# Neighbourhood attention's bias and mask as one host-gathered tile per unit, in a three-branch encoder on eight cores

**Profile.** How to read it: one execution, slowest core, us unless ns; L and a number is a source line. 1 busy time by engine, 2 the same in 40 slices (tenths; PEclk the granted TensorE clock), 3 DMA queues, 4 the chain that set the end, 5 groups by cost and what they waited for, 6 DMA issues and landing times. The chain is left out here.

```text
span 957.9 us, 14606 instructions; the slowest of 8 cores (939.2 to 957.9 us)
## 1 busy us (share of the span) xinstructions
PE 861.5 (90%) x5458; PEld 831.5 (87%) x5458; DVE 554.4 (58%) x996; ACT 413.5 (43%) x798; POOL 258.0 (27%) x126
## 2 busy tenths in 40 slices
PE   2899995989999988889689999888998999899996
PEld 1899995989999988879578888778998999799986
DVE  2686210105889889996576666136872455574631
ACT  4464101014444444433455666324554555775330
POOL 2010201111221222231354444220001222356662
PEclk9999998989999999998889999986887889999998
DMA  6463229131433534438993661199826422234453
GB/s 167 155 198 92 92 43 95 56 103 51 150 105 119 151 107 153 133 106 252 270 242 78 143 167 60 45 216 224 217 66 179 130 67 68 72 94 118 134 170 116
DMA packets 79084, 124.62 MB, mean 130 GB/s; under 512 B 14503, under 2 KB 59175, under 8 KB 77607
## 3 DMA queue, kind: packets, MB, share of 16 engines
q1 hardware_dynamic: 75703, 111.63, 44.5%
q10 hardware_dynamic: 3312, 12.06, 4.3%
HBM read 98.05 MB, written 25.61 MB: 129 GB/s over the span
## 5 line engine op out<-in xcount | busy, mean ns | idle before, releaser
L954 POOL TENSOR_TENSOR keep_turns<-keep_x,keep_turns 128x1024 fp32r<-128x1024 f32 (+1 forms) x43 | 89.0, 2072 | 191.4 <-ACT keep_turns L947 191.3
L596 DVE RECIPROCAL qk_qk<-qk_qk 128x384 f32<-128x384 f32 (+3 forms) x47 | 113.6, 2416 | 20.4 <-ACT qk_qk L553 20.4
L445 POOL TENSOR_TENSOR early_lo<-keep_x,early_hi 128x1024 fp32r<-128x1024 f32 x17 | 41.1, 2419 | 149.2 <-ACT early_hi L441 149.2
L318 DVE COPY val_v_out<-val_acc 128x256 f32<-128x256 f32 (+1 forms) x51 | 20.8, 409 | 98.8 <-PE val_acc L400 78.1
L634 PE MATMUL qk_acc<-keep_turns,early_hi 128*128 128x416 f32 (+1 forms) x176 | 60.4, 343 | 10.3 <-DVE qk_qk L598 5.5
L553 ACT ACTIVATE qk_qk<-qk_side,keep_eps 128x384 f32<-128x384 f32 (+3 forms) x47 | 26.4, 562 | 95.4 <-DVE qk_qk_lo L606 95.4
L745 POOL TENSOR_TENSOR aa_prob<-aa_prob,aa_stat 128x2048 f32<-128x2048 f32 x12 | 43.2, 3601 | 79.6 <-DVE aa_stat L796 79.6
L635 PE MATMUL qk_acc<-early_kv_lo,early_hi 128*128 128x416 f32 (+1 forms) x176 | 59.4, 337 | 0.0
L636 PE MATMUL qk_acc<-keep_turns,early_lo 128*128 128x416 f32 (+1 forms) x176 | 59.4, 337 | 0.0
L887 PE MATMUL aa_o_ps<-aa_turned,aa_v 128*128 128x128 f32 x384 | 51.5, 279 | 4.7 <-ACT keep_o_a L819 4.7
L887 PEld LDWEIGHTS aa_o_ps<-aa_turned,aa_v 128*128 128x128 f32 x384 | 49.7, 194 | 6.7 <-issue 6.0
(11 more groups left out here) (219 smaller groups left out, 2685.2 us busy)
## 6 DMA issues: line engine op xcount, KB each, us to landing
keep_x<-in_w_qk SPq DMA_DIRECT2D x25, 512.0 KB, 4.3
keep_turns<-q SPq DMA_DIRECT2D x96, 96.0 KB, 6.0
keep_turns<-k_a SPq DMA_DIRECT2D x16, 512.0 KB, 7.8
keep_x<-in_w_mrg ACTq DMA_DIRECT2D x15, 512.0 KB, 4.1
grid_raw<-rpb_pad SPq DMA_DIRECT2D x48, 160.0 KB, 4.8
keep_x<-in_x SPq DMA_DIRECT2D x12, 512.0 KB, 4.0
keep_x<-in_w_mrg SPq DMA_DIRECT2D x12, 512.0 KB, 4.5
v_a<-val_v_out SPq DMA_DIRECT2D x32, 128.0 KB, 3.1
```

Of the source, the lines that this page charges most:

```text
L445: pool_e.tensor_tensor(w_lo[n % n_w], w_raw[n % 2], w_hi[n % n_w].bitcast(F32), ALU.subtract).then_inc(w_low, 1)
L596: dve.reciprocal(r[:, 0:w], r[:, 0:w]).then_inc(inv_ready, 1)
L954: pool_e.tensor_tensor(w_lo[j % n][:, 0:ks, :], raw[j % n][:, 0:ks, :], w_hi[j % n][:, 0:ks, :].bitcast(F32), ALU.subtract).then_inc(w_low, 1)
```

**Timings so far.**

- median of 2 runs: 957.47 us (955.15 to 959.8)
- the profiled execution: 959.74 us
- its spans, core by core: 947.6, 939.3, 949.7, 957.9, 942.7, 949.2, 944.9, 939.2 us
- their granted clock, 1 is full: 0.960, 0.963, 0.937, 0.937, 0.967, 0.964, 0.963, 0.968
- busy, core 3: PE 861.5 us (90%), PEld 831.5, DVE 554.4 (58%), ACT 413.5, POOL 258.0
- moved, core 3: 79084 packets, 124.62 MB, 14503 of them under 512 B
- the value stage on core 3 ends: about 206 us
- the grid stage on core 3: about 621 to 724 us

**Reference program.**

```
h = rms_norm(x, norm_g);  p = h @ w_in            # split into q, k, v, z of A, B, C and gates ga, gb, gc
A: 4 heads, differential attention over all keys, ALiBi
B: 8 heads, neighbourhood attention on a grid 64 tokens wide
C: 8 heads on 2 kv heads, sliding window of 128, ALiBi, a sink logit
m = sum of sigmoid(g) * ((o * silu(z)) @ w_proj)  over A, B, C;   y = x + m @ w_out
```

```
s[i, j] = q . k[rs + i, cs + j] / 8 + rpb[head, rs + i - r + 7, cs + j - c + 15]
p = softmax over the 128 pairs (i, j);   o = sum p * v
```

**Patch.** The host gathers bias and mask: for each unit one tile of 128 x 640, `rpb[head, row difference, column difference]` where the pair is in the neighbourhood and -1e30 elsewhere, 24 of them (`bias_b`).

- In the value stage `rpb`, `padded`, the four transposes, `bias_cols`, its copy, the store to `rpb_pad` and their semaphores go. One small load and two steps on DVE go with them.
- In the grid stage `raw`, `mask` and L1229 go. A unit's tile is read by one transfer of 128 rows of 2560 B into a ring of five: three of the buffers lie in `near`, where the mask was, two are new. Tiles 0 to 2 are read near the end of attention A, where the mask was read. Tiles 3 and 4 are read in the stage without a wait, and tile u from 5 on once `masked` counts u - 4, so when L1076 of unit u - 5 is done. `before` only waits for the unit's tile.

```diff
             def load_small():
                 sp.wait_ge(h_ready, SLOTS)
-                sp.dma_start(rpb, t["rpb"].rearrange("(p n) c -> p n c", n=BIAS_FOLD)).then_inc(loaded, 16)
...
             for n in range(2, len(passes) + 1):
-                if n == 3:
-
-                    sp.wait_ge(bias_ready, 1)
-                    sp.dma_start(t["rpb_pad"].rearrange("g c e -> c g e"), bias_cols.rearrange("c (g e) -> c g e", e=GRID_ROWS)
-                                 ).then_inc(bias_stored, 16)
...
-            sp.wait_ge(bias_stored, 16)
...
-                step(dve.memset(padded, 0.0))
...
-                dve.wait_ge(made, 1)
-                step(dve.tensor_copy(padded[:, :, middle:middle + BIAS_COLS], rpb))
...
                 if j == ends[1]:
-                    dve.wait_ge(bias_turned, 1)
-                    dve.tensor_copy(bias_cols.rearrange("c (p n) -> c n p", n=BIAS_FOLD), bank[0][0][:, :, 0:rows]
-                                    ).then_inc(bias_ready, 1)
...
-                if j == ends[1] - 2:
-
-                    pe.wait_ge(made, n_bias)
-                    pe.wait_ge(lo_done, 2 * SLOTS)
-                    for n in range(BIAS_FOLD):
-                        last = pe.transpose(bank[0][0][:, n, 0:rows], padded[:, n, :], const["ident"][0:rows, 0:rows])
-                    last.then_inc(bias_turned, 1)
...
-            ahead["mask"](sp)
+            ahead["bias"](sp)
...
+def bias_tiles(near):
+    w = SEE_B * P
+    return [near[:, n * w:(n + 1) * w] for n in range(BIAS_AHEAD)]
...
+def load_bias(sp, t, bias, bias_in, u):
+
+    slot = u % len(bias)
+    sp.dma_start(bias[slot], t["bias_b"][u]).then_inc(bias_in[slot], 16)
...
-        raw = [pool.sb(f"raw{s}", [P, GRID_W * GRID_ROWS]) for s in range(slots)]
-        bias = [pool.sb(f"bias{s}", [P, w]) for s in range(2)]
-        mask = space[:, 0:OWN * w].rearrange("p (i c) -> p i c", c=w)
-        raw_in, made = pool.sems("raw_in", slots), pool.sem("made")
-
-        def load_raw(sp, u):
+        bias = bias_tiles(near) + [pool.sb(f"bias{s}", [P, w])[:] for s in range(BIAS_AHEAD, slots)]
+
+        def load(sp, u, masked):
             if u >= slots:
-                sp.wait_ge(made, u - slots + 1)
-            for a in range(2):
-                start = ((u * 2 + a) * PAD_W + 1) * GRID_ROWS
-                src = bass.AP(t["rpb_pad"].tensor, start, [[GRID_ROWS, GRID_W], [1, GRID_W * GRID_ROWS]])
-                sp.dma_start(raw[u % slots][a * GRID_W:(a + 1) * GRID_W, :], src).then_inc(raw_in[u % slots], 16)
+                sp.wait_ge(masked, u - slots + 1)
+            if u >= BIAS_AHEAD:
+                load_bias(sp, t, bias, bias_in, u)
 
         def before(dve, u):
-            if u == 0:
-                dve.wait_ge(mask_in, 16)
-            dve.wait_ge(raw_in[u % slots], 32 * (u // slots + 1))
-            dve.tensor_tensor(bias[u % 2][:].rearrange("p (e c) -> p e c", c=GRID_W),
-                              raw[u % slots][:].rearrange("p (c e) -> p e c", e=GRID_ROWS)[:, :, ::-1],
-                              mask[:, u % OWN, :].rearrange("p (e c) -> p e c", c=GRID_W), ALU.add).then_inc(made, 1)
-            dve.wait_ge(made, u + 1)
+            dve.wait_ge(bias_in[u % slots], 16 * (u // slots + 1))
```

More of the change, by code:

```diff
@@ L54 @@
 GRID_ROWS = 2 * SEE_B
-BIAS_ROWS = H_B * OWN * 2 * GRID_ROWS
+BIAS_AHEAD = 3
 Z_EARLY = 4
@@ L129, in stage_values @@
         x, square, norm_g = scratch["x"], scratch["square"], scratch["norm_g"]
[L131 to L136, removed]
+        ends_at = np.cumsum([4 * HD, 2 * HD, 2, 2])
+        lam_in, lam_prod, lam_sum, lam_exp = (square[:, end - size:end] for end, size in zip(
+            (int(e) for e in ends_at), (4 * HD, 2 * HD, 2, 2)))
+        ones_f = norm_g[:, 0:P]
         lam_in, lam_prod = (part.rearrange("p (n c) -> p n c", c=HD) for part in (lam_in, lam_prod))
@@ L1051, in _ @@
                 load_one(0)
-            table["load"](sp, 0)
-            table["load"](sp, 1)
+            table["load"](sp, 0, masked)
+            table["load"](sp, 1, masked)
             load_v(0)
@@ L1059, in _ @@
                     load_one(u // OWN + 1)
-                table["load"](sp, u)
+                table["load"](sp, u, masked)
         @block.gpsimd
@@ new lines, in stage_attend_grid @@
+        bias = bias_tiles(near) + [pool.sb(f"bias{s}", [P, w])[:] for s in range(BIAS_AHEAD, slots)]
+        def load(sp, u, masked):
+            if u >= slots:
+                sp.wait_ge(masked, u - slots + 1)
+            if u >= BIAS_AHEAD:
+                load_bias(sp, t, bias, bias_in, u)
+        def before(dve, u):
+            dve.wait_ge(bias_in[u % slots], 16 * (u // slots + 1))
+        table = {"load": load, "before": before, "of": lambda u: bias[u % slots], "scale": lambda a: 1.0}
@@ L1249, in before, with load @@
                 dve.wait_ge(dist_in, 16)
-        def load(sp, u):
+        def load(sp, u, masked):
             if u == 0:
@@ L1496, in build_program @@
     dram("q", [N_Q, 2, P, TQ])
-    dram("rpb_pad", [BIAS_ROWS // GRID_ROWS, PAD_W, GRID_ROWS])
     with ExitStack() as ctx:
@@ L1555, in build_program @@
         o_a = keep.sb("o_a", [P, H_A, TQ])
-        mask_in, first_in = keep.sem("mask_in"), keep.sem("first_in")
+        bias_in, first_in = keep.sems("bias_in", BIAS_AHEAD + 2), keep.sem("first_in")
         (k, q_hi, q_lo), _ = window_operands(space_r, H_B, KEYS_B * P)
         ahead = {"head": lambda sp: load_head(sp, t, "k_b", 0, 0, (4, 0), q_hi[0], q_lo[0], k[0], first_in),
-                 "mask": lambda sp: sp.dma_start(near[:, 0:OWN * SEE_B * P], t["mask_b"].rearrange("p i c -> p (i c)")
-                                                 ).then_inc(mask_in, 16)}
+                 "bias": lambda sp: [load_bias(sp, t, bias_tiles(near), bias_in, u) for u in range(BIAS_AHEAD)]}
         z += gate_tiles("z", range(Z_EARLY, Z_EARLY + GRID_FROM))
@@ L1567, in build_program @@
         place = lambda j: z[Z_EARLY + j] if j < N_ZJ else g[j - N_ZJ]
-        stage_attend_grid(nc, t, const, h, ring, place, range(GRID_FROM, SLIDE_FROM), near, mask_in, space_r, first_in, o_b)
+        stage_attend_grid(nc, t, const, h, ring, place, range(GRID_FROM, SLIDE_FROM), near, bias_in, space_r, first_in, o_b)
         g += gate_tiles("g", range(SLIDE_FROM - N_ZJ, N_G))
@@ L1633, in core_tables @@
                     if rs <= key_row < rs + MAX_KH:
[L1634 removed]
                         at = (2 * n + e) * GRID_W
[L1636 removed]
+                        bias_at[i, row == a, at:at + GRID_W, 0] = np.where(seen_col[row == a], key_row - r + MAX_KH - 1, -1)
+                        bias_at[i, row == a, at:at + GRID_W, 1] = key_diff[row == a]
         for n in range(SEE_C):
@@ L1679, in core_arrays @@
     nothing = np.zeros((P, D), np.float32)
-    out, bias_row = core_tables(core)
+    out, bias_at = core_tables(core)
     out["x"] = np.concatenate([nothing if n is None else x[n * P:(n + 1) * P] for n in slots])
     out["x_own"] = x[first * P:first * P + TQ].T.reshape(KD, P, TQ)
-    out["rpb"] = a["rpb_b"][0][:, bias_row, ::-1].reshape(BIAS_ROWS, BIAS_COLS)
+    seen = bias_at[..., 0] >= 0
+    bias = np.full((H_B,) + seen.shape, NEG, np.float32)
+    bias[:, seen] = a["rpb_b"][0][:, bias_at[..., 0][seen], bias_at[..., 1][seen]]
+    out["bias_b"] = bias.reshape(H_B * OWN, P, SEE_B * P)
     return out
```

28 lines of the change are left out of this document (10 added, 18 removed).

**Forecast.** PE, busy nine tenths of the span, was taken to bound the kernel, with holes in the value and grid stages. 959.74 - 13.9 (value) - 9.0 (grid) = 936.8, minus 2.27 gives 934.5 us; range 924 to 942.

**Outcome.** The kernel now needs 3.2% less time.

The changed kernel takes **926.46 us** (median; 920.23 to 1005.45), the kernel before on the same chip 956.85 (955.15 to 962.99). The ratio is **0.968, interval 0.9644 to 0.9716**: 30 us less. The forecast was 934.5, in a range of 924 to 942. The time is inside the range and on the forecast side, but 8 us lower than the forecast and outside the 930 to 938 that had a chance of 0.60. The rest of this text is largely about those 8 us.

What follows compares the result with a forecast made beforehand.

Steps and rivals of the forecast that it cites:

- The value stage: Value stage: job 39's copy at 158.77 instead of 172.71, PE's hole gone; 13.9 us saved.
- The load chain: Value stage: last chunk of second v_b weights ready at 153.3, wanted at 155.9; fits by 2.6 us.
- Rival C: Value stage: the hole stays, weights and v_b stores being late by themselves; only 9.4 us gained, 948; chance 0.03.
- the removed DVE work and the load: Value stage: memset, two copies and the load of rpb stand beside a full PE; worth nothing.
- The first units of the grid stage: Grid stage: unit 0 stays at 639.35, unit 2 at 642.98, unit 3 follows by 1.9; stage saves 9.0 us.
- The pace of the steady part: Grid stage, core 3: PE is full, so L1229 isn't on the path; units 4 to 23 keep 3.013 us each.
- The clock "taken as unchanged": Grid stage, core 3: the granted clock of 0.81 in the steady part stays as before.
- rival A: Grid stage, core 3: the 0.81 stretch doesn't come; 924 us; chance 0.12.
- Rival D: Whole kernel: denser PE makes 0.81 last longer; 35 us more gives 943, 183 us about 977; chance 0.11, slower 0.02.
- It fits: Grid stage transfers: each tile has 14 us of lead, and 71.5 us of full engines stand in 83 us.
- rival B: Grid stage: transfers bound its first half, so half of the 9.0 us stays; 939 us; chance 0.12.
- signs of being wrong: DVE or L1157 waiting for tiles, k or q; longer 0.81 stretch; new slowest core; value stage end moved under 11 us.

Runs made afterwards that it cites:

- e3: e2 with one line altered: the table's 240 KB stored in 128 runs of 1920 B instead of 6144 of 40 B; 929.53 us profiled, ratio 0.9745 when measured again.
- e12: e3 without the store, its wait and the place in DRAM: the table is built in SBUF and left there; ratio 0.9728.
- e11: The change with the padded table's 240 KB in DRAM still set aside, never written or read; ratio 0.9663.
- e1: The kernel before with the change's value stage alone, the padded table sent ready made by the host; ratio 0.9815.
- e4: The change with one more DVE operation per unit, an addition of a tile of zeros; ratio 0.9843.
- e9: The change with two additions of zeros per unit on DVE; 942.59 us, ratio 0.9837.
- e2: The change's grid stage with the value stage of before, which still builds and stores a table nobody reads; ratio 0.9954.
- c0: The change itself, unaltered, measured a second time on another chip; median 932.77 us, ratio 0.9675.

**Why the prediction was right or wrong.**

**The value stage** came as worked out. The hole was `rpb_pad`'s store (e3). Job 39's copy was forecast for 158.77 and stands at 158.07, a saving of 14.6 against 13.9. The load chain fits, PE being full in both stretches, and the clock stays at 1.00. Rival C falls.

**What failed there** is the sentence that the removed DVE work and the load "lie beside a PE that has no hole there ... and are worth nothing". In its own stage that is so. In the next one it isn't: e12 against e11 puts the making of the table at about 7 us of mean core end, and by the stage's marks 5 of them are in the stage of queries and keys. I had looked for the cost of removed work only where it stood, and had put it at nothing. So e1 gained 22.3 us, of which job 39's copy shows 14.8 (mean 173.2 to 158.4).

**The first units of the grid stage** came as worked out. Units 0 to 2 take 624.85 - 621.24 = 3.61 us, forecast 3.63; unit 3 follows by 1.47, forecast 1.9. On core 0 the first five intervals fell from 18.8 to 10.0 us: 8.8, where the forecast had 9.0 for the stage.

**The pace of the steady part** failed. "In the steady part of core 3 it isn't on the path" is true of core 3 at 0.81, where PE's 2.50 us become 3.0 and exceed what DVE needs, 2.6 in its steps without a wait. At 1.00 it is false (the change, e4 and e9). I had the earlier trace rows before me, core 0 in the same stretch: PE idle 1.6 us of 39 and DVE busy 35.31. I read only the clock in it. PE full at one clock says nothing of the pace at the other. The term that is missing is 2.78 - 2.50 = 0.28 us for each of 18 units, 5.0 us on every core that runs at 1.00.

**The clock "taken as unchanged"** failed for the profiled execution. The 0.81 stretch didn't come, which was rival A, given 0.12; its 924 is nearer to the 926.46 than my 934.5. On core 3 it makes up the rest of the difference in the grid stage: 15.9 us gained (74.87 to 58.98) against 9.0. It isn't the program's, though. In e2 the stretch stands elsewhere, on all four cores of die 0 (mean clocks 0.934 to 0.939, the other die's 0.963 to 0.969). Its tables, core 0 and core 4 from 540 to 600:

```profile
540.00:600.00 60.00, 59.32 (x343) 54.72 (x343) 37.01 (x83) 31.90 (x44) 19.25 (x7) 0.81 0.45 119
```

```profile
540.00:600.00 60.00, 57.42 (x391) 52.40 (x390) 39.50 (x85) 36.84 (x52) 25.13 (x8) 1.00 0.34 91
```

And it comes to the change in some executions (c0). So the profiled execution of the kernel before held a low stretch of cores 2 and 3 that I built into the sum as if it were part of the kernel. The list of cores said so: two neighbours 0.023 to 0.031 under the other six. Rival D, more clock lost by a denser PE, didn't come in the profiled execution: the change's core 0 is full for 35 us at 1.00. Whether the change makes the times of 942 to 1005 us more frequent is open: three of twelve here against none of ten of the kernel before, but none of six against one of twelve (1002.19) in the second measurement. The Trainium skill (TensorE: Matmul & The Clock Gate, Part 1: The HAM clock gate) has the limiter at 13/16 take a whole die. The traces agree with the level, 0.81. With the scope they agree in e2, where it took cores 0 to 3, and not in before, where it took cores 2 and 3 while core 0 of their die stood at 1.00.

**"It fits"** failed, and with it a part of rival B came. Three things under it were wrong together. The lead of a tile was 5 x 3.0 - 0.9 = 14 us; at the true pace of 2.52 it is 11.7, less than the latest landing of 12.9. A tile doesn't go out at once when it may, but up to 3.0 us later on core 3, behind the next head's transfers. And the 71.5 us of full engines were set against 83, the length of the stretch in the kernel before. With the 9.0 us that I had just taken off it would have been 74, and in the change core 3 has 66.7, from the first product at 605.97 to unit 20 at 672.64. Table by stretches, core 3 of the change:

```profile
604.00:680.00 76.00, 69.41 (x504) 65.22 (x503) 29.64 (x134) 40.09 (x96) 7.18 (x3) 1.00 0.88 215
```

The price is 4.0 us on core 3 and 5.5 on core 1 (58.98 and 60.5 against 55.0). Core 1 is now the last, as it also has the longest stage of queries and keys, 255.4. So the faster pace gave back part of its own gain. Two of the signs of being wrong came with it: DVE waiting for tiles, and a new slowest core.

**The sum for core 3**: 14.6 to job 39, 3.5 from there to unit 0 (in part the making of the table, by the above), 15.9 in the grid stage, 3.2 after it, where core 3 stood at 0.81 until about 780 before; 37.2 in all. Forecast: 13.9 and 9.0. Of the 14.3 missing, 6.9 are in the grid stage (pace and clock, less the late tiles) and 6.7 outside both stages. That the time lies inside my range is in part luck: the range reached down for rival A, and the gains that I had left out (pace, making of the table) were partly paid back by the late tiles.

**What to carry to other kernels.**

Work out which engine sets the pace at **each** clock that the trace shows, since an operation that is hidden on a core at 0.81 can set the pace on one at 1.00; and take the profiled core's low stretch out of the sum when its neighbours' rows don't have it. When a step gets faster, shorten the lead of every buffer that is counted in steps, and the time in which the bytes must come, before saying that the transfers fit; and see what stands ahead of a load in its queue before making the ring longer. A store in runs of 40 B holds all that stands behind it: look for a full DMA share beside few GB/s, and lay the data out anew before removing the work.

**What the runs showed that I had not expected.**

An addition of two 128x640 float tiles takes 0.805 us when both are read straight, and 1.343 us when one is read reversed and with a stride of ten floats, as L1229 did: 67% more. Operation, shape and type are the same, but no run changed the way of reading alone.

The stage of queries and keys has two courses, 241 to 248 and 249 to 256 us, in one and the same kernel on different cores. The short one was not met on any core of the kernels that do a few more DVE and PE operations some 50 us earlier. The clock's 0.81 stretch came to a pair of neighbouring cores in one profile and to a whole die in another (e2), and low mean clocks came to kernels with the change and without. Its place differed too: 621 to 780 us in the kernel before, 472 to 635 in e2.
